# Mixers with eight spare products at each turn; the last stage's first half of the mixed rows turned, and two output tiles made, within the stick-breaking part

## What was changed

In the mixers, `Swa.turn` issues 8 spare products instead of 3 at 15 of the 16 steps. In the last stage the turn of the mixed rows is split in two: columns 0 to 3 (the differential half) are turned into banks 6 and 7 in a stream of their own, at a place 7 us behind the planned start of the stick-breaking part; the first two tiles of the output product, which need these four columns only, have places 18 and 27 us behind it. The other four columns and six tiles follow the stick-breaking part. The output product's banks are 6, 7, 0, 1 instead of 4, 5, 0, 1, and `split` is allocated ahead of `Stick`'s buffers.

```diff
--- before.py
+++ after.py
@@ -852,7 +852,7 @@
         def turn(i):
             if i >= 1:
                 pe.wait_ge(self.s_te, i)
-            keep_busy(K, 6, 3 if i else 34)
+            keep_busy(K, 6, 8 if i else 34)
             pe.wait_ge(self.s_n, i + 1)
             for h in range(2):
                 for c in range(2):
@@ -1493,22 +1493,22 @@
 class Turn:
 
 
-    def __init__(self, K, name, src, dst, banks, gains, at, idle=(0, 0, 0)):
+    def __init__(self, K, name, src, dst, banks, gains, at, idle=(0, 0, 0), ks=range(KD)):
         self.K, self.src, (self.hi, self.lo), self.banks, self.gains, self.at = K, src, dst, banks, gains, at
-        self.idle = idle
+        self.idle, self.ks = idle, ks
         self.nb = len(src)
         self.s_t, self.s_h, self.s_l = K.sem(name + "_turned"), K.sem(name + "_high"), K.sem(name + "_low")
 
     def bank(self, k):
         w = self.nb * P
-        return self.banks[k // 2][:, (k % 2) * w:(k % 2) * w + w]
+        return self.banks[(k - self.ks[0]) // 2][:, (k % 2) * w:(k % 2) * w + w]
 
     def pe(self, pe, ready):
         yield self.at
         keep_busy(self.K, self.idle[0], self.idle[1])
         for sem, value in ready:
             pe.wait_ge(sem, value)
-        for k in range(KD):
+        for k in self.ks:
             for b in range(self.nb):
                 ins = self.K.nc.tensor.transpose(self.bank(k)[:, b * P:(b + 1) * P], self.src[b][:, k * P:(k + 1) * P],
                                                  self.K.ident[:, :])
@@ -1517,14 +1517,14 @@
 
     def act(self, act):
         yield self.at
-        for k in range(KD):
-            act.wait_ge(self.s_t, k + 1 + (k + 1) % 2)
+        for k in self.ks:
+            act.wait_ge(self.s_t, k - self.ks[0] + 1 + (k + 1) % 2)
             act.activation(self.hi[:, k, :], self.bank(k), ACT.Copy, scale=self.gains[k]).then_inc(self.s_h, 1)
 
     def dve(self, dve):
         yield self.at
-        for k in range(KD):
-            dve.wait_ge(self.s_h, k + 1 + (k + 1) % 2)
+        for k in self.ks:
+            dve.wait_ge(self.s_h, k - self.ks[0] + 1 + (k + 1) % 2)
             dve.scalar_tensor_tensor(out=self.lo[:, k, :], in0=self.bank(k), scalar=self.gains[k],
                                      in1=self.hi[:, k, :].bitcast(F32), op0=ALU.mult,
                                      op1=ALU.subtract).then_inc(self.s_l, 1)
@@ -2248,6 +2248,45 @@
                 self.W.product(pe, self.first + n * self.CH + c, self.mix.rows,
                                [self.K.ps[self.banks[n * self.nb + b]][:, :] for b in range(self.nb)],
                                c * self.W.KK, c == 0, c == self.CH - 1)
+
+    def dve(self, dve):
+        for n in range(2):
+            yield self.at[(n + 1) * self.CH]
+            dve.wait_ge(self.W.s_used, self.first + (n + 1) * self.CH)
+            for b in range(self.nb):
+                x = self.half.x[b][:, n * 512:(n + 1) * 512]
+                dve.tensor_tensor(x, x, self.K.ps[self.banks[n * self.nb + b]][:, :], ALU.add).then_inc(self.s_x, 1)
+
+
+class Out2Early:
+
+
+    def __init__(self, K, W, plan, half, parts, banks, early):
+        self.K, self.W, self.half, self.parts, self.banks, self.nb = K, W, half, parts, banks, half.nb
+        self.CH = KD // W.KK
+        self.E = self.CH // 2
+        self.at = early + plan.take([W.us] * (2 * self.CH - self.E))
+        self.first = W.add([K.i["w_out_2"][n, c] for n in range(2) for c in range(self.CH // 2)], self.at[:2 * self.CH])
+        self.s_x = K.sem("out2_added")
+
+    def tile(self, pe, i):
+        n, c = divmod(i, self.CH)
+        part = self.parts[c // self.E]
+        if i in (0, self.E):
+            pe.wait_ge(part.s_l, len(part.ks))
+        self.W.product(pe, self.first + i, part.rows,
+                       [self.K.ps[self.banks[n * self.nb + b]][:, :] for b in range(self.nb)],
+                       c * self.W.KK, c == 0, c == self.CH - 1)
+
+    def early(self, pe):
+        for i in range(self.E):
+            yield self.at[i]
+            self.tile(pe, i)
+
+    def pe(self, pe):
+        for i in range(self.E, 2 * self.CH):
+            yield self.at[i]
+            self.tile(pe, i)
 
     def dve(self, dve):
         for n in range(2):
@@ -2869,19 +2908,20 @@
             plan.us = p2.at[2 * p2.CH + 2] + 0.5
             diff = Diff(K, plan, half, [(p2.s_te, 2 * nb)], (half.s_bm, 1),
                         {"s": (0, 1), "t": (4, 5), "o": (6, 7)}, (), [(p2.s_val, nb)], (3, 14))
+        split = [K.sb(ctx, f"turned_{n}", [P, KD, nb * P], F32R) for n in ("high", "low")]
         with ExitStack() as K.phase:
             stick = Stick(K, plan, half, diff.done() + p2.done(), {"z": (0, 1), "r": (2, 3), "o": (4, 5)},
                           (0.0, 0.6, 1.1, 2.0, 2.45, 2.85, 3.3, 3.85, 4.2), True, (12, 8))
         K.phase = ctx
-        split = [K.sb(ctx, f"turned_{n}", [P, KD, nb * P], F32R) for n in ("high", "low")]
         at = plan.take([half.tail_us])
-        t2 = Turn(K, "mix", [half.mix[:, b, :] for b in range(nb)], split, four,
-                  [K.diffw[:, 0:1]] * 4 + [K.vecT[:, V_SBN:V_SBN + 1]] * 4, at[0], (6, 14, 7))
-        o2 = Out2(K, W, plan, half, t2, (4, 5, 0, 1))
+        mixed, gains = [half.mix[:, b, :] for b in range(nb)], [K.diffw[:, 0:1]] * 4 + [K.vecT[:, V_SBN:V_SBN + 1]] * 4
+        ta = Turn(K, "mix_first", mixed, split, [K.ps[j][:, :] for j in (6, 7)], gains, stick.at[0] + 7.0, (0, 0, 0), range(4))
+        tb = Turn(K, "mix_second", mixed, split, four[2:4], gains, at[0], (0, 14, 7), range(4, KD))
+        o2 = Out2Early(K, W, plan, half, (ta, tb), (6, 7, 0, 1), [stick.at[0] + 18.0, stick.at[0] + 27.0])
         at = plan.take([half.tail_us, half.tail_us])
         n2 = Norm2(K, "norm_ffn", half.x, un, at[0])
         t3 = Turn(K, "ffn_rows", [un[:, b, :] for b in range(nb)], split, four,
-                  [K.vecT[:, V_N22 + k:V_N22 + k + 1] for k in range(KD)], at[1], (6, 20, 6))
+                  [K.vecT[:, V_N22 + k:V_N22 + k + 1] for k in range(KD)], at[1], (4, 20, 6))
         ffn = Ffn(K, W, plan, half, t3, (4, 5, 6, 7), (0, 1, 2, 3))
         block = ctx.enter_context(nc.Block())
 
@@ -2892,7 +2932,8 @@
         @block.tensor
         def _(pe):
             weave(in_turn(t1.pe(pe, []), p2.pe(pe)),
-                  in_turn(diff.pe(pe), stick.pe(pe), t2.pe(pe, stick.done()),
+                  in_turn(ta.pe(pe, diff.done()), o2.early(pe)),
+                  in_turn(diff.pe(pe), stick.pe(pe), tb.pe(pe, stick.done()),
                           o2.pe(pe), t3.pe(pe, [n2.done]), ffn.pe(pe)))
 
         @block.gpsimd
@@ -2901,17 +2942,17 @@
 
         @block.scalar
         def _(act):
-            weave(W.highs(act),
+            weave(W.highs(act), ta.act(act),
                   in_turn(t1.act(act), p2.act(act)),
                   in_turn(diff.act(act),
-                          stick.act(act), t2.act(act), n2.act(act, lambda b: [(o2.s_x, nb + b + 1)]), t3.act(act),
+                          stick.act(act), tb.act(act), n2.act(act, lambda b: [(o2.s_x, nb + b + 1)]), t3.act(act),
                           ffn.act(act)))
 
         @block.vector
         def _(dve):
-            weave(half.dve(dve, 20.0), W.lows(dve, 0, 2),
+            weave(half.dve(dve, 20.0), W.lows(dve, 0, 2), ta.dve(dve),
                   in_turn(t1.dve(dve), p2.dve(dve)), in_turn(diff.dve(dve), stick.dve(dve),
-                          t2.dve(dve), o2.dve(dve), n2.dve(dve), t3.dve(dve), ffn.dve(dve)))
+                          tb.dve(dve), o2.dve(dve), n2.dve(dve), t3.dve(dve), ffn.dve(dve)))
 
 
 def stage_block2(K, ctx):
```

## What the kernel has to compute

```python
# block 1: sliding-window attention, 8 heads of 64, blocks of 128 rows against 256 keys, sinks and ALiBi
sc = q @ k^T - slopes * dist; m = max(sc, sink)
p = exp(sc - m); p = p / (sum(p) + exp(sink - m)); o = p @ v
# block 1, beside it: chunked gated linear attention (gla_mixer)
# block 2: differential attention (y_diff, 512 columns) and stick-breaking attention (y_sb, 512 columns)
a = exp(log_sigmoid(z) + rem) below the diagonal;  y_sb = rms_norm_2(a @ v, sb_out_norm_w)
y_diff = rms_norm_2(y_diff, diff_out_norm_w) * (1 - lambda_init)
mix = concat([y_diff, y_sb]);  h = h + mix @ w_out          # 1024 x 1024
u2 = rms_norm_2(h, norm2_w);   h = h + (silu(u2 @ w_gate) * (u2 @ w_up)) @ w_down
```

## Baseline

| what | us |
|---|---|
| median of 3 runs | 2362.72 (2362.11 to 2369.01) |
| profiled execution, its own time | 2364.64 |
| its span in the trace | 2362.8 |
| TensorE busy | 2127.9 (90%) |
| VectorE busy | 1506.8 (64%) |
| ScalarE busy | 993.9 (42%) |
| GpSimd busy | 939.2 (40%) |
| mean granted TensorE clock | 0.974 |

### Profiler output for the unedited kernel

How to read it: one execution, slowest core, us unless ns; L and a number is a source line. 1 busy time by engine, 2 the same in 40 slices (tenths; PEclk the granted TensorE clock), 3 DMA queues, 4 the chain that set the end, 5 groups by cost and what they waited for, 6 DMA issues and landing times. The chain is left out here.

```text
span 2362.8 us, 24970 instructions
## 1 busy us (share of the span) xinstructions
PE 2127.9 (90%) x8631; PEld 1393.9 (59%) x8631; DVE 1506.8 (64%) x2989; ACT 993.9 (42%) x2306; POOL 939.2 (40%) x696
## 2 busy tenths in 40 slices
PE   7998888999999777786999998898999989898999
PEld 4787676555555323332666444565666667777887
DVE  5758456789895677755677975676777763472111
ACT  3215534434333222232543578445334345465443
POOL 3532003343434433443333433333344306235887
PEclk9998899999999999999999999999999999999999
DMA  7730045999999999999999999999999963103554
GB/s 272 265 116 1 1 189 215 394 419 410 420 405 394 420 419 421 420 419 420 388 395 367 416 417 333 396 393 381 420 419 420 419 258 146 72 1 118 180 184 160
DMA packets 111082, 726.76 MB, mean 308 GB/s; under 512 B 12520, under 2 KB 13547, under 8 KB 29803
## 3 DMA queue, kind: packets, MB, share of 16 engines
q0 software_dynamic: 74800, 540.59, 56.1%
q1 hardware_dynamic: 35520, 184.43, 20.7%
q10 hardware_dynamic: 634, 0.14, 0.0%
HBM read 716.45 MB, written 8.66 MB: 307 GB/s over the span
## 5 line engine op out<-in xcount | busy, mean ns | idle before, releaser
L1386 PE MATMUL ps<-uv_ring_a,expert_diag_a 128*128 128x512 f32 x1920 | 891.0, 609 | 129.1 <-ACT expert_diag_a L1362 110.6
L1151 POOL DMA_INDIRECT uv_ring_a<-in_peer_uv_dram,expert_idx x512 | 587.0, 1146 | 930.2 <-PE ps L1386 895.8
L1303 DVE CUSTOM_DVE_ANT_0 uv_ring_a<-uv_ring_a,x_rows 128x1024 f32<-128x1024 f32 x512 | 620.5, 1220 | 156.8 <-DMA uv_ring_a<-in_peer_uv_dram,expert_idx 156.0
L1386 PEld LDWEIGHTS ps<-uv_ring_a,expert_diag_a 128*128 128x128 f32 x1920 | 359.3, 193 | 568.7 <-issue 356.8
L1347 ACT ACTIVATE expert_gelu_a<-expert_dot_a 128x2 f32<-128x2 f32 x256 | 52.1, 204 | 766.0 <-DVE expert_dot_a L1303 765.8
L1476 DVE TENSOR_TENSOR w_low_a<-w_raw,w_high_a 128x1024 fp32r<-128x1024 f32 x142 | 173.5, 1223 | 186.9 <-ACT w_high_a L1468 186.3
L1476 POOL TENSOR_TENSOR w_low_b<-w_raw,w_high_b 128x1024 fp32r<-128x1024 f32 x96 | 229.3, 2392 | 157.6 <-ACT w_high_b L1468 104.5
L1468 ACT CAST w_high_a<-w_raw 128x1024 fp32r<-128x1024 f32 x146 | 151.0, 1038 | 90.2 <-PE ps L1489 71.0
L1362 ACT ACTIVATE expert_diag_a<-ident,expert_weight_a 128x128 f32<-128x128 f32 x480 | 169.2, 395 | 6.4 <-PE ps L1386 5.9
L1468 ACT CAST w_high_b<-w_raw 128x1024 fp32r<-128x1024 f32 x98 | 102.8, 1052 | 110.0 <-PE ps L1489 78.0
L1353 ACT ACTIVATE expert_weight_a<-expert_gelu_a,expert_gate 128x1 f32<-128x1 f32 x512 | 123.0, 287 | 8.9
(11 more groups left out here) (475 smaller groups left out, 3483.3 us busy)
## 6 DMA issues: line engine op xcount, KB each, us to landing
w_raw<-in_w_gu_dram SPq DMA_DIRECT2D x44, 1024.0 KB, 7.5
w_raw<-in_w_in_dram SPq DMA_DIRECT2D x24, 1024.0 KB, 5.8
w_raw<-in_w_down_dram SPq DMA_DIRECT2D x22, 1024.0 KB, 6.9
w_raw<-in_w_out_dram SPq DMA_DIRECT2D x16, 1024.0 KB, 7.7
w_raw<-in_w_peer_q_dram SPq DMA_DIRECT2D x16, 1024.0 KB, 9.4
in_raw<-in_w_in_dram SPq DMA_DIRECT2D x20, 512.0 KB, 6.8
uv_ring_a<-in_peer_uv_dram,expert_idx POOLq DMA_INDIRECT x512, 13.9
swab<-in_w_ada_dram SPq DMA_DIRECT2D x13, 512.0 KB, 6.6
```

The costliest lines, as they stand in the source:

```text
L1151: pool.indirect_dma_start(out=self.ring[:, n % self.RING, :], out_offset=None, in_=K.uv, in_offset=bass.IndirectOffsetOnAxis(ap=K.idx[self ...
L1303: dve.tensor_tensor_reduce(u, u, self.h[b][:, :], 1.0, 0.0, ALU.mult, ALU.add, self.a[:, s:s + 1]).then_inc(self.s_dot, 1)
L1386: ins = nc.tensor.matmul(self.bank(half), self.diag[q % self.DIAGS][:, :], self.ring[:, n % self.RING, D + 512 * half:D + 512 * half + 512 ...
```

## Forecast, written ahead of the run

Mixer turns were taken as bound by the softmax ScalarE scales, with TensorE's clock lowered, and the stick-breaking part by busy TensorE. Mixers 3 us less, last stage 0.6 less: 2362.7 - 3 - 0.6 = 2359 us, range 2347 to 2369.

## Timing with the edit

New time over old: 1.0031, so close to no change.

The changed kernel takes 2371.47 us (median of 20 runs, 2364.18 to 2376.7), the kernel before 2362.87 us beside it (20 runs, 2358.28 to 2369.26). The ratio is 1.0031, 95% interval [1.0023, 1.0040]: slower by 0.31% (the quotient of the two medians is 1.0036, within the interval). A single execution of either kernel can lie 6 to 7 us from its median, so an effect of a few microseconds is read from stretches of the traces and from medians of many runs, not from one span.

A forecast was written before the change was run, and what follows sets the result against it.

The forecast's parts named there:

- two weight lows on GpSimd: Stick-breaking part: queued between the stick lows they can hold TensorE; 1 us charged, including the turn's highs and lows.
- the middle of the part: Stick-breaking part: TensorE busy 10.00 of 10.00 us was taken as the state of the part.
- Five more spares at each turn: Mixers, fifteen turns: at most 1.6 us each, overrunning the gap by 0.2 us or nothing; 5 us on the path for all.
- bring back 8 by the clock: Mixers: stretches at 1.2 GHz return to full clock, 8 us back; with the spares' cost, net 3 us less.
- spares in the way at most turns: Mixers: spares on the path, 15 x 1.1 = 16 us less 4 us of clock, 2374 us; slower had chance 0.14.
- one group of four lows: Turn behind the stick-breaking part: one of two groups, 1.66 us for one, goes away, about 1.6 us less.
- only move: Last stage: eight transposes and two tiles go into the stick-breaking part; what leaves the output product is paid inside.

The follow-up runs named there:

- Last stage alone: The changed kernel with three spares again instead of eight in the mixers; ratio to the kernel before 1.0019 [1.0002, 1.0035], 4.5 us.
- spares alone: The kernel before with eight spares instead of three in the mixers, its last stage unchanged; 2367.62 us against 2364.32, ratio 1.0013 [0.9998, 1.0029].

## Looking back

### Why the prediction was wrong

The prediction was 2359 us in a range of 2347 to 2369, with a 14% chance of slower by over 0.3%. The kernel became slower by 0.31% [0.23, 0.40], 2371.47 us against 2362.87.

**The main cause.** The half turn and the two weight splits were put at the start of the stick-breaking part, where its first chain runs from scores over ScalarE, VectorE and GpSimd back to TensorE, with nothing but a fixed number of spares for TensorE to do meanwhile. That part grew from 64.0 to 76.6 us, and only 7.0 us came back behind it. With the weights split ahead of the part and the half turn some steps later, it took 69.95 us, and the time was 1.0003 times that of before [0.9988, 1.0019], below the interval of the changed kernel: the loss was gone, with all the early products still in place.

**What the collision consisted of.** The moved work itself took 5.96 us. Of the other 6.63 us, 5.88 were made at the start of the part. Either delay alone was enough for TensorE to wait there. With the weights split ahead and only the half turn at the start, all 5.88 us stayed (a wait of 2.98 us, and 4.51 us instead of 2.50 for the ten fixed spares behind it). With only the weight splits at the start, 3.72 us stayed (2.38 and 4.09 us). The two overlap: taking away the weights alone gave nothing, the turn alone 2.16 us, both together 5.88. Twelve spares put in the wait kept the spares behind it at 2.50 us, the granted clock of the first 14 us at 1.00 instead of 0.82, and gave back 1.44 us of the 5.88; so about 4.4 us are there without the clock's fall. The last 0.75 us came near the end of the part, where the clock fell once more. It did so in all five traces that have the collision and in none of the three without it, but behind the same short waits (about 0.8 and 1.4 us); why is open.

**The step that failed.** The prediction charged 1 us for "two weight lows on GpSimd" and the turn's highs and lows on busy engines. What that 1 us stood for came out at 6.6 us, 5.9 of them at the start. The prediction took the middle of the part, where TensorE is busy 10.00 of 10.00 us and the others run ahead of it, for the whole, and the work was put at the start, where nobody runs ahead. It also took a weight low as 2.3 us of GpSimd alone. In the trace a mask addition on VectorE that takes 0.42 us beside an idle GpSimd took 2.18 us and ended 0.28 us behind GpSimd's low; a softplus of 0.68 us took 2.85 us and ended 0.55 us behind the second. The trace before shows the same on a smaller scale: 1.66 us instead of 0.69 beside a stick low. The Trainium skill, "SBUF — State Buffer", section "Who interferes with whom", states that a VectorE instruction with two SBUF inputs contends with a GpSimd instruction that reads SBUF, and that issue order decides which of the two blocks. The durations just given agree with it, so a weight low on GpSimd is a hold of VectorE as well. The clock was left out of the last stage altogether: the busy 10 us of the middle showed 1.00, and that the start would open a wait was not asked.

**The step that missed in the mixers.** Five more spares at each turn were to cost 5 us on the path and to bring back 8 by the clock, net 3 less. Alone they gave a ratio of 1.0013 [0.9998, 1.0029]. The mechanism is there: where the granted clock was 0.89 and 0.66 in two stretches of 20 us it was 1.00 in the profile of the changed kernel, TensorE's waits fell by 8.6 us, and the stage by 2.8. But in other traces with eight spares the clock fell in places all the same, and their mixers took 118 to 125 us, mean 121.1, against 121.0 and 120.4 in the two with three spares. As an estimate from these traces: the granted clocks (0.87 and 0.86 with three spares; 0.97, 0.97, 0.94, 0.92, 0.92 and 0.92 with eight) put 31 and 34 us of the stage at 1.2 GHz with three spares and 15 us on average with eight. Among the six with eight, 13 to 14 us more at 1.2 GHz went with 5.4 us more of time. By that the clock gave back about 7 us, and the spares, which were to cost 5, took about 7 as well. The first profile, which showed 2.8 us less, would have confirmed the prediction by chance. The 14% for a slower kernel stood for another path, too: spares in the way at most turns, 2374 us, which would have made the mixers some 12 us longer.

**The steps that held.** The turn behind the stick-breaking part lost one group of four lows and became 1.57 us shorter; 1.6 was forecast. That the two tiles and eight transposes "only move" held within 0.5 us where nothing collides: 5.96 us went in, 5.44 us came out of the output product. So by the traces the sound part of the change in the last stage is worth 5.96 - 5.44 - 1.57 = -1.05 us; the times are too wide to show it.

**What stays open.** Last stage alone (1.0019 [1.0002, 1.0035]) and spares alone (1.0013) add up to the 0.3%, but whether the spares cost 2 or 3 us or nothing lies within their intervals. The feed-forward part was 2.04 us longer in the profile after. In that trace and in the one with the weights split ahead the granted clock of the 40 us around 2185 us was 0.96 and the part about 190.6 us; in the other four traces with a split turn it was 1.00 there and the part took 188.6 to 189.2 us, as before (188.6). So this is a fall of the clock in some executions and is not put down to the change.

### What to carry to other kernels

Work moved under a stretch where TensorE is full is better not put at its start: until the pipeline is filled, its first chain is a latency chain, and an item that stands ahead of it in the order of VectorE, ScalarE or GpSimd can delay it in full, as the four turn lows and the weight splits did here. A low part made on GpSimd is to be counted on VectorE too, where VectorE reads two SBUF operands beside it. When two items are put at one place, take both away before judging either, since each may be enough to make the same wait. And a gain seen in one profile, in a stage where the clock wanders, needs a few traces of the same stage before it counts.

### What the runs showed of the hardware

- VectorE's operations with two SBUF inputs are held by a GpSimd operation on SBUF that began first: 0.42 us became 2.18 and 0.68 became 2.85, ending 0.28 us (256 columns) and 0.55 us (512 columns) behind GpSimd's. An operation with one of its inputs in PSUM kept its 0.69 us beside the same GpSimd operation.
- TensorE's clock fell at single waits of 2.38 and 2.97 us in otherwise dense work: the granted clock of the first 14 us of the part was 0.82 instead of 1.00, and ten spares, part of them at 1.2 instead of 2.4 GHz, took 4.09 and 4.48 us instead of 2.50. Filled with spares, the same wait left the clock at 1.00 and the ten spares at 2.50 us. The Trainium skill, "TensorE: Matmul & The Clock Gate", section "What's actually happening", puts it that the throttled state is the default and activity releases it; the filled wait agrees.
- Eight spares of 128 columns at each turn raised TensorE's busy time in the mixers to 18 to 19 of 20 us in most stretches and still did not hold the clock in every execution: 0.83 in two stretches of 20 us in one trace, 0.91 and 1.00 in the same two in another.
